# Making the routing gates of two quarters at once and keeping them in DRAM

## The chip, the cores and the metric

The kernel runs on one core of a Trainium2 chip. Its engines are TensorE (PE in the profile; PEld is its weight load), VectorE (DVE), ScalarE (ACT), GpSimd (POOL) and SyncE (SP). They run side by side and wait for one another by semaphores; each takes its own instructions in the order in which they are written. The metric is the time of one execution on the device in microseconds (us), lower is better.

## The reference

The reference is one inference step of a two-layer decoder for 288 tokens (256 of a prompt, 32 of eight samples), width 1024. Each layer has a mixer (a gated MLP in the first, dilated attention in the second) and then a PEER block. The PEER block is where the change lies and where most of the time goes. For each token and each of 8 heads it picks 16 of 16384 experts by two sets of 128 keys, weighs them by a softmax g, and sums their outputs:

```python
    expert = e1 * N_KEYS + e2
    g = jax.nn.softmax(top_s, axis=-1)
    a = jnp.einsum('td,thkd->thk', h, u_tab[expert]).astype(jnp.float32)
    coef = (g * jax.nn.gelu(a)).astype(h.dtype)
    return jnp.einsum('thk,thkd->td', coef, v_tab[expert])
```

## The kernel before

The kernel gathers no experts. It computes GELU(U h) for all 16384 experts, multiplies the result C by a gate that is zero for experts that were not picked, and multiplies by all of V. Tokens are the 288 columns of every product. The 128x128 experts are cut by their second key into four quarters of 32 keys (`EQ`). C of a quarter is 128 x 32 x 288, so 32 rows of 288 tokens per partition, and there are two buffers for it, `C[:, q % 2]`.

**Products in three parts.** A weight block comes from DRAM into a ring (SP's queue). ScalarE copies each half block of 128x1024 rounded to fp32r (`w_hi`, L1094) and VectorE subtracts to get the rest (`w_lo`, L1547). TensorE sums three matmuls, high x high, high x low and low x high (L691, L692, L697 in `product`). The same is done with C, as `C_hi` (ScalarE, `upper_C`, L1104) and `C_lo` (VectorE, `lower_C`, L1602), in eight chunks (`CCHUNKS`: 1, 2, 3, 4, 4, 5, 6 and 7 of the 32 rows). There is one `C_hi` buffer; `C_lo` lies where C lay.

**Stages.** After U's first quarter, which is done whole, seven stages of 32 halves follow in each layer, the same order on all engines (`STAGES`): U 1, V 0, U 2, V 1, U 3, V 2, V 3. I call U 2 U's third stage, V 1 V's second, V 2 V's third, and V 3 the last. A half is one half block, eight tiles, 24 matmuls. ScalarE makes `w_hi` three halves ahead (`HI_LEAD`), VectorE `w_lo` two (`LO_LEAD`). In a U stage ScalarE does the GELU of half h as soon as that half has ended (L1116), which gives row h of C. In a V stage eight output chunks are each summed over four halves, and VectorE adds them to the residual xT (L1609).

**Gates.** The gates of one quarter are made in 36 groups of 8 tokens. For a group VectorE makes one-hot rows in half precision (`one_hot_group`): which of 32 second keys (L1573), which of 128 first keys (L1577), and the first of these times each of the gate's two parts (L1582). TensorE multiplies them, 8 tokens times 2 parts, 16 matmuls of 32 columns (`gate_groups`, L665), into one of two PSUM banks, and VectorE multiplies that bank into C (`apply_gates`, L1592), and after it makes the one-hots of the group two further on (`LEAD`). So a quarter's gates are applied to C itself, behind the U stage that made it. They are spread over four stages, from `WINDOWS_OF_GATES`: quarter 0 in U 1, 1 in V 0, 2 in V 1, 3 in V 2.

**Splitting C.** When a quarter's gates are all applied, C_hi and C_lo follow. For quarters 1 and 2 this happens in the U stage after it, one chunk per half in halves 0 to 7: ScalarE's `step` of half h does `w_hi` three halves on, the GELU, then C_hi of chunk h. For quarters 0 and 3 no U stage lies between, so it happens at the start of the V stage itself. For quarter 3 C's gates are applied until V's third stage ends, and the C_hi buffer is read until then.

Of the kernel before, what the change touches and what calls it, by code (L numbers as in the profile page):

```python
# [27 lines left out]
F32 = mybir.dt.float32  # L28
# [7 lines left out]
P = 128  # L36
# [25 lines left out]
WINDOWS_OF_GATES = [(0, 15), (3, 15), (0, 15), (0, 15)]  # L62
# [43 lines left out]
STAGES = [("up", 1, 0, None), ("down", 0, 1, (0, [0, 1, 2], {0: [3], 1: [4, 5], 2: [6], 3: [7]})),  # L106
          ("up", 2, None, (1, [], {h: [h] for h in range(8)})), ("down", 1, 2, None),
          ("up", 3, None, (2, [], {h: [h] for h in range(8)})), ("down", 2, 3, None),
          ("down", 3, None, (3, [0, 1, 2], {0: [3], 1: [4, 5], 2: [6], 3: [7]}))]
# [12 lines left out]
def due(done, of, q):  # L122

    first, last = WINDOWS_OF_GATES[q]
    return min(GR, max(0, (16 * done - first * of) * GR // ((last - first) * of)))


def gated_after(q):


    out = {h: [] for h in range(EQ + 1)}
    for it in range(2):
        for s in range(128):
            for j in range(due(s, 128, q), due(s + 1, 128, q)):
                out[16 * it + s // 8 + 1].append(GR * it + j)
    return out
# [15 lines left out]
def build(nc, i, o):  # L152
    A0, D0 = starts(TO_ACT), starts(TO_DVE)
    with ExitStack() as ctx:
# [41 lines left out]
        hots, hots_at = place("hots", [P, 1664])  # L196
# [56 lines left out]
        here2 = hots[:, 1536:1664].bitcast(F16).rearrange("p (a e t) -> p a e t", a=GT // 2, t=2)  # L253
        C = view(big, 0, 2, EQ, T)

# [67 lines left out]
        gate_full, gate_free = sem("gate_full"), sem("gate_free")  # L323
        dstep = sem("dstep")
# [53 lines left out]
        def _(pool):  # L378
# [30 lines left out]


# [23 lines left out]
            pool.dma_start(o["v_sample"], av[0:NSAMP, 2, :]).then_inc(kv_saved, 16)  # L434
            for c in (0, DC // 2):
                pool.wait_ge(h_ready, 4 * DC + c + DC // 2)
                pool.dma_start(o["yT"][:, c:c + DC // 2, :], hT[:, c:c + DC // 2, :]).then_inc(out_done, 16)
# [6 lines left out]
        def _(pe):  # L444
# [177 lines left out]
            def peer(layer):  # L622
# [30 lines left out]
                def gate_groups(q, done, of, it):  # L653


                    if q is None:
                        return
                    nth = layer * NQ + q
                    for j in range(due(done, of, q), due(done + 1, of, q)):
                        pe.wait_ge(hot_ready, it * GR + (nth * NGG + j + 1))  # L660

                        pe.wait_ge(gate_free, it * GR + (nth * NGG + j - 1 + CREDIT))
                        for t in range(GT):
                            for c in range(GATE_PARTS):
                                g = pe.matmul(ps[:, 6 + j % 2, t * EQ:(t + 1) * EQ], hot1[:, j % RH, t // 2, :, t % 2],  # L665
                                              hot2[:, j % RH, c, t // 2, :, t % 2], start=(c == 0), stop=(c == GATE_PARTS - 1))
                        g.then_inc(gate_full, 1)
# [48 lines left out]
                def down(q, gates=None):  # L716
# [4 lines left out]
                    with pe.Fori(0, 2) as it:  # L721
                        for h in range(16):
# [4 lines left out]
                            for t in range(8):  # L727
                                e = (h % 4) * 8 + t
                                for k, (e0, _) in enumerate(CCHUNKS):
                                    if dc == 0 and e == e0:  # L730
                                        pe.wait_ge(C_lo_made, c0 + k + 1)
                                last = product(ps[:, 4 + dc % 2, 0:T], h, t, C_hi[:, e, :], C_lo[:, q % 2, e, :],
                                               e == 0, e == EQ - 1)
                                if e == EQ - 1:
                                    last.then_inc(dve_full, 1)
                                gate_groups(gates, h * 8 + t, 128, it)
                    state["half"] += EQ
# [6 lines left out]
                up(1, 0)  # L744
                down(0, 1)
                up(2)
                down(1, 2)
                up(3)
                down(2, 3)
# [237 lines left out]
        def _(act):  # L987
# [80 lines left out]
            def peer(layer):  # L1068
# [28 lines left out]
                def gates_applied(q):  # L1097
                    act.wait_ge(gate_free, (layer * NQ + q + 1) * NGG + CREDIT)
                    if q:
                        act.wait_ge(dve_full, D0[f"V{layer}"] + q * DC)  # L1100
# [5 lines left out]
                def up(nth, q, split=None):  # L1106
# [11 lines left out]
                    if split is not None:  # L1118
                        gates_applied(split)
                    for h in range(8):  # L1120
                        step(h)
                        if split is not None:
                            upper_C(split, CCHUNKS[h:h + 1])
# [4 lines left out]
                def down(nth, split=None):  # L1128
# [4 lines left out]
                    if split is not None:  # L1133
# [4 lines left out]
                        n = 1  # L1138
                    for k in range(n, 8):
                        upper_part(k0 + k)  # L1140
                    left = min(EQ, SPLIT - k0)
                    with act.Fori(1, left // 8) as it:
# [129 lines left out]
        def _(dve):  # L1272
# [84 lines left out]
            dve.engine_nop().then_inc(gate_free, CREDIT)  # L1357
            dve.wait_ge(consts_loaded, 16 * 3)
# [83 lines left out]
            def peer(layer):  # L1442
# [121 lines left out]
                def one_hot_group(q, j):  # L1564


                    s = j % RH
                    tok = slice(j * GT, (j + 1) * GT)
                    pairs = GT // 2
                    before = (layer * NQ + q) * NGG + j  # L1570
                    if before:
                        dve.wait_ge(hot_ready, before)
                    step(dve.tensor_tensor(here2, iota_twice[:, q * EQ:(q + 1) * EQ, :].unsqueeze(1).broadcast_to(  # L1573
                                               (P, pairs, EQ, 2)),
                                           halves[:, 1, tok].rearrange("p (a t) -> p a t", t=2).unsqueeze(2).broadcast_to(
                                               (P, pairs, EQ, 2)), ALU.is_equal))
# [4 lines left out]
                    for c in range(GATE_PARTS):  # L1581
                        last = dve.tensor_tensor(hot2[:, s, c], here2,  # L1582
                                                 parts[:, c, tok].rearrange("p (a t) -> p a t", t=2).unsqueeze(2)
                                                 .broadcast_to((P, pairs, EQ, 2)), ALU.mult)
                    last.then_inc(hot_ready, 1)

                def apply_gates(q, j):

                    dve.wait_ge(gate_full, (layer * NQ + q) * NGG + j + 1)
                    dst = C[:, q % 2, :, j * GT:(j + 1) * GT]  # L1590
                    src = ps[:, 6 + j % 2, 0:GT * EQ].rearrange("p (t e) -> p e t", t=GT)
                    dve.scalar_tensor_tensor(out=dst, in0=src, scalar=1.0 / GATE_SCALE, in1=dst,  # L1592
                                             op0=ALU.mult, op1=ALU.mult).then_inc(gate_free, 1)
                    if j + LEAD < NGG:
                        one_hot_group(q, j + LEAD)
# [14 lines left out]

                for nth, (kind, q, gates, lows) in enumerate(STAGES):

                    if gates is not None:
                        for j in range(LEAD):
                            one_hot_group(gates, j)
                        dve.wait_ge(act_free, A0[f"U{layer}"] + (gates + 1) * EQ)
                        made = gated_after(gates)
                    if lows is not None:
                        dve.wait_ge(gate_free, (layer * NQ + lows[0] + 1) * NGG + CREDIT)
                        lower_C(lows[0], lows[1])  # L1620
                    for h in range(EQ):
# [4 lines left out]
                        if gates is not None:  # L1626
                            for j in made[h]:
                                apply_gates(gates, j)
                        if kind == "down" and h % 4 == 3:
# [186 lines left out]
```

## Time and profile before

| what | value |
|---|---|
| median of three runs | 2396.37 us (2395.57 to 2397.67) |
| the profiled execution | 2394.41 us, span 2392.6 us |
| TensorE busy | 97% of the span, 19577 matmuls |
| VectorE busy | 65% |
| ScalarE busy | 35% |
| DMA queue of SP | 324.16 MB, 39.7% of the 16 engines |

The span runs from the first to the last instruction; the execution's own time lies around it. A matmul's end is modelled and matmuls overlap, so the step from one start to the next is read for the pace, not the length of one. The chain of waits says what ended last; the timeline gives, behind an instruction, the time its engine was idle before it and who ended that.

### The profile page before, as it was taken

To read this page: it belongs to the slowest core of one execution; us is meant where nothing else is said; L and a number is where in the kernel's file an instruction comes from. 1 tells how busy PE (TensorE), PEld (TensorE's weight loads), DVE (VectorE), ACT (ScalarE), POOL (GpSimd) and SP (SyncE) were. 2 spreads that over 40 slices of the span, in tenths; PEclk is the share of its full clock that TensorE was granted. 3 is DMA by queue.
4 is the path that set the end of the run, shared out by engine and by line. 5 is a ranking of instruction groups with operands and counts; after the bars stand their busy time and mean duration, and the time that the engine had idled before them with its cause. 6 is when DMAs were issued, how large, how long until landed. Compare 5 with 4: busy or idle time off the path is not lost.

```text
span 2392.6 us, 47473 instructions
## 1 busy us (share of the span) xinstructions
PE 2322.0 (97%) x19577; PEld 2167.2 (91%) x19577; DVE 1565.7 (65%) x3539; ACT 843.9 (35%) x1131; POOL 55.7 (2%) x95
## 2 busy tenths in 40 slices
PE   7999999999999999999999999999999999999996
PEld 5889878989999999998987697799899999999996
DVE  5566598788755864686423368977877388548743
ACT  4534212342253244324323231133424422542432
POOL 1000000000000000002031000000000000000000
PEclk9999999999999999999999999999999999999998
DMA  5434333433444444446484243434344444444341
GB/s 206 163 106 159 124 131 134 142 137 127 141 160 157 141 149 167 143 142 215 163 245 132 86 141 124 141 131 137 124 140 157 161 147 137 168 162 141 125 157 71
DMA packets 51513, 349.02 MB, mean 146 GB/s; under 512 B 6368, under 2 KB 6384, under 8 KB 11664
## 3 DMA queue, kind: packets, MB, share of 16 engines
q1 hardware_dynamic: 44928, 324.16, 39.7%
q0 software_dynamic: 6448, 22.96, 3.1%
q8 instruction: 95, 1.56, 0.3%
q14 instruction: 42, 0.34, 0.0%
HBM read 342.83 MB, written 4.26 MB: 145 GB/s over the span
## 4 chain that ended last, share of the span: by engine, by line
PE 94%; ACT 3%; DVE 2%; issue 1%; DMA 0%; POOL 0%; DVEq 0%; ACTq 0%; POOLq 0%
PE ps L691 21%; PE ps L697 20%; PE ps L692 19%; PE ps L681 10%; PE ps L665 5%; PE ps L904 1%; ACT C_hi L1104 1%; PE ps L538 1%; PE ps L539 1%; PE ps L540 1%; PE ps L579 1%; PE ps L826 1%; PE ps L802 1%; PE ps L583 1%; PE ps L581 1%; PE ps L634 1%
## 5 line engine op out<-in xcount | busy, mean ns | idle before, releaser
L1547 DVE TENSOR_TENSOR w_lo<-ring,w_hi 128x1024 fp32r<-128x1024 f32 x448 | 544.6, 1222 | 278.6 <-ACT w_hi L1094 268.8
L1094 ACT ACTIVATE w_hi<-ring 128x1024 fp32r<-128x1024 f32 x448 | 473.6, 1057 | 634.3 <-PE ps L692 633.1
L691 PE MATMUL ps<-C_hi,w_hi 128*128 128x288 f32 x2048 | 626.5, 306 | 20.8 <-DVE C_lo L1602 20.3
L697 PE MATMUL ps<-C_hi,w_lo 128*128 128x288 f32 x2048 | 607.1, 296 | 0.0
L692 PE MATMUL ps<-C_lo,w_hi 128*128 128x288 f32 x2048 | 606.2, 296 | 0.0
L691 PE MATMUL ps<-h_hi,w_hi 128*128 128x288 f32 x1536 | 460.2, 300 | 0.0
L692 PE MATMUL ps<-h_lo,w_hi 128*128 128x288 f32 x1536 | 453.4, 295 | 0.0
L697 PE MATMUL ps<-h_hi,w_lo 128*128 128x288 f32 x1536 | 452.1, 294 | 0.0
L691 PEld LDWEIGHTS ps<-C_hi,w_hi 128*128 128x128 f32 x2048 | 386.5, 189 | 26.6 <-DVE C_lo L1602 20.0
L692 PEld LDWEIGHTS ps<-C_lo,w_hi 128*128 128x128 f32 x2048 | 388.3, 190 | 0.0
L697 PEld LDWEIGHTS ps<-C_hi,w_lo 128*128 128x128 f32 x2048 | 386.9, 189 | 0.0
L697 PEld LDWEIGHTS ps<-h_hi,w_lo 128*128 128x128 f32 x1536 | 289.3, 188 | 0.0
L692 PEld LDWEIGHTS ps<-h_lo,w_hi 128*128 128x128 f32 x1536 | 288.6, 188 | 0.1
L691 PEld LDWEIGHTS ps<-h_hi,w_hi 128*128 128x128 f32 x1536 | 287.9, 187 | 0.1
L681 PE MATMUL ps<-hT,ring 128*128 128x288 f32 x1024 | 249.3, 406 | 1.5 <-issue 1.5
L681 PEld LDWEIGHTS ps<-hT,ring 128*128 128x128 f32 x1024 | 194.2, 190 | 55.4 <-issue 1.9
L1116 ACT ACTIVATE big<-ps 128x288 f32 (+1 forms) x192 | 79.0, 411 | 347.9 <-PE ps L697 347.9
L1577 DVE TENSOR_TENSOR hots<-iota_twice,halves 128x1024 f16<-128x1024 f16 x288 | 197.3, 685 | 0.0
L665 PE MATMUL ps<-hots 128*128 128x32 f16 x4608 | 163.6, 177 | 0.0
L1609 DVE TENSOR_TENSOR xT<-xT,ps 128x288 f32<-128x288 f32 x64 | 29.1, 454 | 193.4 <-PE ps L697 193.4
L665 PEld LDWEIGHTS ps<-hots 128*128 128x128 f16 x4608 | 134.9, 97 | 21.3
L1582 DVE TENSOR_TENSOR hots<-hots,parts 128x256 f16<-128x256 f16 x576 | 140.3, 285 | 0.0
(250 smaller groups left out, 2474.8 us busy)
## 6 DMA issues: line engine op xcount, KB each, us to landing
ring<-in_U SPq DMA_DIRECT2D x128, 1024.0 KB, 4.8
ring<-in_V SPq DMA_DIRECT2D x128, 1024.0 KB, 4.9
ring<-in_peer_q SPq DMA_DIRECT2D x16, 1024.0 KB, 4.8
ring<-in_w_in_v SPq DMA_DIRECT2D x8, 1024.0 KB, 6.0
ring<-in_w_in_u SPq DMA_DIRECT2D x8, 1024.0 KB, 4.8
ring<-in_w_out SPq DMA_DIRECT2D x8, 1024.0 KB, 4.9
big<-in_cache POOLq DMA_DIRECT2D x16, 512.0 KB, 6.4
big<-in_cache POOLq DMA_DIRECT2D x48, 128.0 KB, 6.7
```

The costliest lines, as they stand in the source:

```text
L538: one = pe.matmul(out, ew_hi[:, h % HI_SLOTS, at], eh_hi[:, c, :], start=(c == 0), stop=False)
L665: g = pe.matmul(ps[:, 6 + j % 2, t * EQ:(t + 1) * EQ], hot1[:, j % RH, t // 2, :, t % 2], hot2[:, j % RH, c, t // 2, :, t % 2], start=(c = ...
L681: last = pe.matmul(ps[:, j % 4, 0:T], ring[:, r, at:at + P], hT[:, c, :], start=(c == 0), stop=(c == DC - 1))
L691: one = pe.matmul(out, w_hi[:, h % HI_SLOTS, at], hi, start=start, stop=False)
L692: two = pe.matmul(out, w_hi[:, h % HI_SLOTS, at], lo, start=False, stop=False)
L697: return pe.matmul(out, w_lo[:, h % (2 * R), at], hi, start=False, stop=stop)
L1094: act.activation(w_hi[:, k % HI_SLOTS, :], ring[:, bl % R, (k % 2) * HBLK:(k % 2 + 1) * HBLK], ACT.Copy).then_inc(hi_made, 1)
L1116: act.activation(C[:, q % 2, e, :], ps[:, h % 4, 0:T], ACT.Gelu_apprx_tanh).then_inc(act_free, 1)
L1547: dve.tensor_tensor(w_lo[:, n % (2 * R), :], ring[:, n // 2 % R, n % 2 * HBLK:(n % 2 + 1) * HBLK], w_hi[:, n % HI_SLOTS, :], ALU.subtract) ...
L1577: dve.tensor_tensor(hot1[:, s], iota_twice[:].unsqueeze(1).broadcast_to((P, pairs, NK, 2)), halves[:, 0, tok].rearrange("p (a t) -> p a t" ...
L1582: last = dve.tensor_tensor(hot2[:, s, c], here2, parts[:, c, tok].rearrange("p (a t) -> p a t", t=2).unsqueeze(2) .broadcast_to((P, pairs, ...
L1609: dve.tensor_tensor(xT[:, dc, :], xT[:, dc, :], ps[:, 4 + dc % 2, 0:T], ALU.add).then_inc(dve_free, 1)
```

## The change

The gates of quarters 2 and 3 are now made together, in groups whose second keys are 64 in place of 32. There are three sets of 36 groups per layer: `FIRST` (quarter 0, in U 1) and `SECOND` (quarter 1, in V 0) as before, and the last set, 28 groups of it in U's third stage (`LAST_UP`: 14 in each 16 halves) and 8 in the first 12 halves of V's second (`LAST_DOWN`). A gate matmul of that set has 64 columns and fills a whole PSUM bank. C of quarters 2 and 3 isn't there yet, so ScalarE copies the bank to SBUF (`gates_go_out`), two groups to a piece of 128x1024, and POOL stores each piece in DRAM (`kept`, 18 pieces per layer of 512 KB). When all are stored, POOL loads them back by quarter, 18 loads of 256 KB each, into four slots (`keep_gates`); stores and loads use the same SBUF. VectorE multiplies them into C (`apply_kept`), quarter 2 in halves 17 to 28 of V's second stage, quarter 3 in halves 2 to 19 of V's third.

So quarter 3 is gated well before V's third stage ends. The last stage's C_hi chunks 0 to 5 are made in halves 29 to 31 of it, each chunk when the last output chunk has read these rows of C_hi; chunks 6 and 7 follow when it has ended. C_lo chunks 0 to 4 are written in halves 30 and 31, the others in the last stage.

The core of the diff (the one-hots' operands and the wait counts are left out):

```diff
-WINDOWS_OF_GATES = [(0, 15), (3, 15), (0, 15), (0, 15)]
+FIRST = (0, 0, GR, (0, 15))
+SECOND = (1, 0, GR, (3, 15))
+LAST_UP = (2, 0, 14, (0, 15))
+LAST_DOWN = (2, 28, 8, (0, 12))
...
+          ("up", 2, LAST_UP, (1, [], {h: [h] for h in range(8)}), None),
+          ("down", 1, LAST_DOWN, None, (2, {17 + p * 2 // 3: [] for p in range(NPIECES)})),
+          ("up", 3, None, (2, [], {h: [h] for h in range(8)}), None),
+          ("down", 2, None, (3, [], {30: [0, 1, 2], 31: [3, 4]}), (3, {2 + p: [] for p in range(NPIECES)})),
+          ("down", 3, None, (3, [], {0: [5], 1: [6], 2: [7]}), None)]
...
+            def keep_gates(layer):
+                for n in range(NPIECES):
+                    pool.wait_ge(gates_moved, layer * NGG + 2 * n + 2 + CREDIT)
+                    pool.dma_start(kept[layer, n], gates_go[:, n % 2].rearrange("p e t -> p (e t)")).then_inc(
+                        gates_saved[n % 2], 16)
+                for k in range(2):
+                    pool.wait_ge(gates_saved[k], 16 * (layer + 1) * NPIECES // 2)
+                for n in range(2 * NPIECES):
+                    half, p = n // NPIECES, n % NPIECES
+                    if n >= IN_SLOTS:
+                        pool.wait_ge(gates_used, layer * 2 * NPIECES + n - IN_SLOTS + 1)
+                    pool.dma_start(gates_come[:, n % IN_SLOTS].rearrange("p e t -> p (e t)"),
+                                   kept[layer, p][:, half * EQ * 2 * GT:(half + 1) * EQ * 2 * GT]).then_inc(
+                                       gates_back[n % IN_SLOTS], 16)
...
+                def gates_go_out(j):
+                    n = layer * NPIECES + j // 2
+                    act.wait_ge(gate_full, (layer * SETS + 2) * NGG + j + 1)
+                    if j % 2 == 0 and n >= 2:
+                        act.wait_ge(gates_saved[n % 2], 16 * (n // 2))
+                    act.activation(gates_go[:, n % 2, :, j % 2 * GT:(j % 2 + 1) * GT],
+                                   ps[:, 6 + j % 2, :].rearrange("p (t e) -> p e t", t=GT),
+                                   ACT.Copy, scale=1.0 / GATE_SCALE).then_inc(gates_moved, 1)
...
+                    if gates == LAST_UP:
+                        made = gated_after(gates)
+                        for h in range(EQ):
+                            for j in made[h]:
+                                gates_go_out(j)
+                            step(h)
+                            upper_C(split, CCHUNKS[h:h + 1])
...
+                            at = {29: (0, 3), 30: (3, 5), 31: (5, 6)}.get(h)
+                            if at:
+                                if h == 29:
+                                    gates_applied(3)
+                                act.wait_ge(halves_begun, layer * SPLIT + nth * EQ + h + 1)
+                                upper_C(3, CCHUNKS[at[0]:at[1]])
...
+                def apply_kept(q, p):
+                    n = 2 * NPIECES * layer + (q - 2) * NPIECES + p
+                    dve.wait_ge(gates_back[n % IN_SLOTS], 16 * (n // IN_SLOTS + 1))
+                    dst = C[:, q % 2, :, 2 * p * GT:2 * (p + 1) * GT]
+                    dve.tensor_tensor(dst, dst, gates_come[:, n % IN_SLOTS], ALU.mult).then_inc(gates_used, 1)
```

Line numbers move: L1094, L1104, L1547, L1573, L1577, L1582, L1602, L665 and L691 of before are L1155, L1177, L1659, L1688, L1692, L1697, L1726, L719 and L745.

VectorE, early in U's third stage of layer 0, before: the steps of halves 1 to 3, each `w_lo` and then `C_lo` of one chunk of quarter 1.

```order
L1602 TENSOR_TENSOR C_lo<-big,C_hi 128x576 [waits C_hi_made]
L1547 TENSOR_TENSOR w_lo<-ring,w_hi 128x1024 [waits hi_made]
L1602 TENSOR_TENSOR C_lo<-big,C_hi 128x864 [waits C_hi_made]
L1547 TENSOR_TENSOR w_lo<-ring,w_hi 128x1024 [waits hi_made]
L1602 TENSOR_TENSOR C_lo<-big,C_hi 128x1152 [waits C_hi_made]
```

The same place now (`hots` holds the one-hots; the 128x512 rows are those of 64 second keys).

```order
L1726 TENSOR_TENSOR C_lo<-big,C_hi 128x576 [waits C_hi_made]
L1659 TENSOR_TENSOR w_lo<-ring,w_hi 128x1024 [waits hi_made]
L1726 TENSOR_TENSOR C_lo<-big,C_hi 128x864 [waits C_hi_made]
L1688 TENSOR_TENSOR hots<-iota_twice,halves 128x512 [waits hot_ready,gate_full]
L1692 TENSOR_TENSOR hots<-iota_twice,halves 128x1024
L1697 TENSOR_TENSOR hots<-hots,parts 128x512 [waits dstep]
L1697 TENSOR_TENSOR hots<-hots,parts 128x512
L1659 TENSOR_TENSOR w_lo<-ring,w_hi 128x1024 [waits hi_made]
L1726 TENSOR_TENSOR C_lo<-big,C_hi 128x1152 [waits C_hi_made]
```

The one-hots of the set's third group (those of the first two stand ahead of the stage) come behind C_lo of chunk 2 (128x864); those of the fourth behind chunk 3, and so on to chunk 7.

TensorE in half 3 of this stage now; before there were products alone.

```order
L760 REGISTER_ALU [waits lo_made]
L745 MATMUL ps<-h_hi,w_hi 128x288 [waits act_free]
L746 MATMUL ps<-h_lo,w_hi 128x288
L751 MATMUL ps<-h_hi,w_lo 128x288
L745 MATMUL ps<-h_hi,w_hi 128x288
L746 MATMUL ps<-h_lo,w_hi 128x288
L751 MATMUL ps<-h_hi,w_lo 128x288
L708 REGISTER_ALU
L716 REGISTER_ALU [waits hot_ready]
L719 MATMUL ps<-hots 128x64 [waits gates_moved]
L719 MATMUL ps<-hots 128x64 x15
```

The third group stands behind two of the half's eight tiles; in halves 4 to 8 a group stands behind 3, 3, 4, 4 and 5.

ScalarE from V's third stage to the last, layer 0, before: C_hi begins when the stage has ended (`dve_full`) and all gates are applied.

```order
L1104 ACTIVATE C_hi<-big 128x288 [waits dve_full,gate_free]
L1104 ACTIVATE C_hi<-big 128x576
L1104 ACTIVATE C_hi<-big 128x864
L1104 ACTIVATE C_hi<-big 128x1152
L1094 ACTIVATE w_hi<-ring 128x1024 [waits halves_begun,landed1]
L1104 ACTIVATE C_hi<-big 128x1152
L1104 ACTIVATE C_hi<-big 128x1440
L1104 ACTIVATE C_hi<-big 128x1728
L1104 ACTIVATE C_hi<-big 128x2016
```

The same place now.

```order
L1177 ACTIVATE C_hi<-big 128x288 [waits halves_begun,gates_used]
L1177 ACTIVATE C_hi<-big 128x576
L1177 ACTIVATE C_hi<-big 128x864
L1155 ACTIVATE w_hi<-ring 128x1024 [waits halves_begun,landed0]
L1177 ACTIVATE C_hi<-big 128x1152 [waits halves_begun]
L1177 ACTIVATE C_hi<-big 128x1152
L1155 ACTIVATE w_hi<-ring 128x1024 [waits halves_begun,landed1]
L1177 ACTIVATE C_hi<-big 128x1440 [waits halves_begun]
L1177 ACTIVATE C_hi<-big 128x1728 [waits dve_full]
L1177 ACTIVATE C_hi<-big 128x2016
```

Only the last two chunks still wait for the stage's end.

## Rows read from the trace of the kernel before

**Rows 1.** The page: busy time by engine, chain of waits, costliest groups.

```profile
PE 2322.0 (97%) x19577; PEld 2167.2 (91%) x19577; DVE 1565.7 (65%) x3539; ACT 843.9 (35%) x1131; POOL 55.7 (2%) x95
...
PE 94%; ACT 3%; DVE 2%; issue 1%; DMA 0%; POOL 0%; DVEq 0%; ACTq 0%; POOLq 0%
...
L1547 DVE TENSOR_TENSOR w_lo<-ring,w_hi 128x1024 fp32r<-128x1024 f32 x448 | 544.6, 1222 | 278.6 <-ACT w_hi L1094 268.8
...
L665 PE MATMUL ps<-hots 128*128 128x32 f16 x4608 | 163.6, 177 | 0.0
```

**Rows 2.** Windows (U 2, V 1, V 2 with V 3 in both layers): length, busy, clock, DMA.

```profile
652.08:754.48 102.40, 102.40 (x771) 102.40 (x770) 52.07 (x49) 51.94 (x71) 0.00 (x0) 1.00 0.48 164
754.48:874.79 120.31, 120.31 (x1346) 117.55 (x1345) 93.79 (x211) 34.25 (x33) 0.00 (x0) 1.00 0.42 140
977.20:1206.39 229.19, 224.36 (x2114) 220.36 (x2113) 145.54 (x264) 73.32 (x70) 12.61 (x20) 0.99 0.50 167
2140.82:2369.37 228.55, 223.03 (x2114) 218.77 (x2112) 142.98 (x257) 73.33 (x70) 0.00 (x0) 1.00 0.39 134
```

**Rows 3.** Timeline of TensorE, one gate group: start, length, engine, line, tiles, count.

```profile
1093.15 0.57 PE L665 MATMUL ps<-hots 128*128 128x32 f16 x16
```

**Rows 4.** Timeline of TensorE, first and last of four gaps, last stage, layer 0.

```profile
1098.23 0.37 PE L691 MATMUL ps<-C_hi,w_hi 128*128 128x288 f32 x1 [1.25 <-DVE C_lo L1602]
...
1110.70 0.40 PE L691 MATMUL ps<-C_hi,w_hi 128*128 128x288 f32 x1 [1.96 <-DVE C_lo L1602]
```

**Rows 5.** Groups by line and form, ScalarE: busy us, mean ns, idle before.

```profile
L1104 ACT ACTIVATE C_hi<-big 128x2016 fp32r<-128x2016 f32 x8 | 15.1, 1883 | 0.0
L1104 ACT ACTIVATE C_hi<-big 128x1728 fp32r<-128x1728 f32 x8 | 13.1, 1642 | 0.0
L1186 ACT ACTIVATE big<-ps 128x512 f32<-128x512 f32 x24 | 12.6, 598 | 39.6 <-PE ps L768 39.6
```

**Rows 6.** Timeline, U 2, halves 2 to 3: first product, GELU of half 2.

```profile
661.68 0.30 PE L691 MATMUL ps<-h_hi,w_hi 128*128 128x288 f32 x1
...
661.88 0.41 ACT L1116 ACTIVATE big<-ps 128x288 f32<-128x288 f32 x1 [1.27 <-PE ps L697]
```

**Rows 7.** Timeline of VectorE in U 2: C_lo of chunks 2 to 7.

```profile
663.13 1.06 DVE L1602 TENSOR_TENSOR C_lo<-big,C_hi 128x864 fp32r<-128x864 f32 x1 [1.54 <-ACT C_hi L1104]
...
666.57 1.36 DVE L1602 TENSOR_TENSOR C_lo<-big,C_hi 128x1152 fp32r<-128x1152 f32 x1 [1.24 <-ACT C_hi L1104]
...
669.77 1.36 DVE L1602 TENSOR_TENSOR C_lo<-big,C_hi 128x1152 fp32r<-128x1152 f32 x1 [0.70 <-ACT C_hi L1104]
...
673.21 1.66 DVE L1602 TENSOR_TENSOR C_lo<-big,C_hi 128x1440 fp32r<-128x1440 f32 x1 [0.94 <-ACT C_hi L1104]
...
676.66 1.96 DVE L1602 TENSOR_TENSOR C_lo<-big,C_hi 128x1728 fp32r<-128x1728 f32 x1 [0.66 <-ACT C_hi L1104]
...
680.10 2.26 DVE L1602 TENSOR_TENSOR C_lo<-big,C_hi 128x2016 fp32r<-128x2016 f32 x1 [0.34 <-ACT C_hi L1104]
```

**Rows 8.** Timeline of VectorE, U 1: one group's one-hots and the next's first.

```profile
520.69 0.28 DVE L1573 TENSOR_TENSOR hots<-iota_twice,halves 128x256 f16<-128x256 f16 x1
520.89 0.68 DVE L1577 TENSOR_TENSOR hots<-iota_twice,halves 128x1024 f16<-128x1024 f16 x1
521.49 0.49 DVE L1582 TENSOR_TENSOR hots<-hots,parts 128x256 f16<-128x256 f16 x2
522.01 0.29 DVE L1573 TENSOR_TENSOR hots<-iota_twice,halves 128x256 f16<-128x256 f16 x1
```

**Rows 9.** Windows soon after the last stage began, layers 0 and 1; clock third last.

```profile
1111.81:1115.22 3.41, 3.41 (x17) 3.34 (x16) 2.14 (x1) 1.06 (x1) 0.00 (x0) 0.54 0.99 333
...
2274.09:2284.09 10.00, 9.13 (x67) 8.89 (x68) 6.22 (x6) 2.12 (x2) 0.00 (x0) 1.00 0.34 124
```

**Rows 10.** DMA issues of POOL: size, median us to landing.

```profile
big<-in_cache POOLq DMA_DIRECT2D x48, 128.0 KB, 6.7
...
mid<-in_dist POOLq DMA_DIRECT2D x1, 768.0 KB, 12.8
```

More of the change, by code:

```diff
@@ L119, with due, gated_after @@
 MEAN_BANK = {1: 7, 2: 3, 3: 3, 4: 3, 5: 7}
[L122 to L128, printed above, removed]
+def due(done, of, gates):
+    _, _, per, (first, last) = gates
+    return min(per, max(0, (16 * done - first * of) * per // ((last - first) * of)))
+def gated_after(gates):
     out = {h: [] for h in range(EQ + 1)}
-    for it in range(2):
+    first, per = gates[1], gates[2]
+    for it in range(1 if gates == LAST_DOWN else 2):
         for s in range(128):
-            for j in range(due(s, 128, q), due(s + 1, 128, q)):
-                out[16 * it + s // 8 + 1].append(GR * it + j)
+            for j in range(due(s, 128, gates), due(s + 1, 128, gates)):
+                out[16 * it + s // 8 + 1].append(first + per * it + j)
     return out
@@ L195, in build @@
         gains, _ = place("gains", [P, 6, DC])
-        hots, hots_at = place("hots", [P, 1664])
+        hots, hots_at = place("hots", [P, 2304])
         work = at_address("work", hots_at, [P, 5632])
@@ L720, in down, with half_of_stage @@
                     c0 = (layer * NQ + q) * len(CCHUNKS)
[L721 removed]
+                    def half_of_stage(it, gates):
                         for h in range(16):
@@ L736, in down @@
                                 gate_groups(gates, h * 8 + t, 128, it)
+                    if gates == LAST_DOWN:
+                        half_of_stage(0, gates)
+                        half_of_stage(1, None)
+                    else:
+                        with pe.Fori(0, 2) as it:
+                            half_of_stage(it, gates)
                     state["half"] += EQ
@@ L1119, in up @@
                         gates_applied(split)
+                        if split:
+                            act.wait_ge(dve_full, D0[f"V{layer}"] + split * DC)
+                    gates = STAGES[nth][2]
+                    if gates == LAST_UP:
[5 more added lines that the diff above has]
+                            upper_C(split, CCHUNKS[h:h + 1])
+                        for j in made[EQ]:
+                            gates_go_out(j)
+                        return
                     for h in range(8):
@@ L1132, in down @@
                     n = 0
-                    if split is not None:
+                    if split == 0:
                         gates_applied(split)
@@ L1138, in down @@
                         n = 1
+                    if split == 3:
+                        act.wait_ge(dve_full, D0[f"V{layer}"] + 3 * DC)
+                        upper_C(split, CCHUNKS[6:])
+                    if nth == 3:
+                        made = gated_after(LAST_DOWN)
+                        for h in range(EQ):
+                            for j in made[h]:
+                                gates_go_out(j)
+                            upper_part(k0 + h)
+                        return
                     for k in range(n, 8):
@@ L1562, in peer, with one_hot_group @@
                         link(dve.tensor_tensor(slots[:, 2, :], slots[:, 2, :], parts[:, c, :], ALU.subtract))
-                def one_hot_group(q, j):
+                def one_hot_group(gates, j):
+                    q = gates[0]
+                    k0, k1 = (q * EQ, (q + 1) * EQ) if q < 2 else (2 * EQ, 4 * EQ)
+                    here, second = (here2, hot2) if q < 2 else (here2_two, hot2_two)
                     s = j % RH
```

117 lines of the change are left out of this document (79 added, 38 removed).

## The prediction

> **What bounds the kernel now.** I read the page first: TensorE is busy 97% of the span, VectorE 65%, ScalarE 35%, and the chain of waits lies on TensorE for 94% [rows 1]. So the question is only what TensorE itself has to do, and where it stands still. Second, the windows by stage. A stage without gates lasts 102.40 us for 768 products, 0.133 us each; the same kind of stage with the 36 gate groups of one quarter lasts 120.31 us [rows 2]. VectorE and ScalarE are busy only 52 us in the stage without gates, so work added to them there is hidden, unless TensorE has to wait for one particular result. Third, the timeline around the places where such results are handed over: this decides the forecast.
>
> **Gate groups on TensorE.** The 36 groups cost 120.31 - 102.40 = 17.91 us [rows 2], 0.497 us each. Before, the last two quarters have 72 groups per layer, 35.8 us. Now 36 groups of 16 matmuls make both, with 64 columns each in place of 32. No row has a 64-column gate matmul. In the trace 16 starts with 32 columns fill 0.57 us, of which the last matmul's own time is 0.177 [rows 1, 3]: (0.57 - 0.177) / 15 = 26 ns from start to start. A product with 288 columns takes 133 ns, 0.463 ns per column, so 64 columns at that rate are 29.6 ns. At 32 columns the same rate would give 15 ns and the row shows 26, so something other than columns holds the short ones; I take the larger of the two, 29.6 ns, since it lies nearest to the 32-column row. A group is then 0.497 + 16 x 0.0036 = 0.555 us, 36 of them 20.0 us, and the saving is 15.8 us per layer, **31.6 us** in all. Bounds: 64 columns at the price of 32 save 35.8 us; a straight line through (32, 26) and (288, 133) gives 39.4 ns, a group of 0.71 us and 20.5 us; a doubled group saves nothing.
>
> The Trainium skill (TensorE: Matmul & The Clock Gate, section Back-to-back issue gap) puts everything from 1 to 64 columns at one floor of about 60 cycles. The 26 ns at 32 columns agree; no run here has shown 64. By that rule the saving would be the upper bound, 35.8 us, in place of the line's 20.5.
>
> **The last stage's start.** In the third and the last stage of V together, 229.19 us in layer 0 and 228.55 in layer 1 [rows 2], two stages of 102.40 and one quarter's gates make 222.7; 6.5 and 5.85 us are lost at the last stage's start. In layer 0 these are four gaps, the first of 1.25 us and the last of 1.96, each ended by VectorE's low part of C [rows 4]. After the change chunks 0 to 5 of C_hi (19 of 32 rows) are made before the third stage ends. Chunks 6 and 7 follow it, and with ScalarE's 1.64 and 1.88 us [rows 5], one w_hi, and on VectorE one w_lo ahead of each chunk, chunk 6 comes about 0.2 us late and chunk 7 about 0.9. So 1.1 us stays, and 5.4 + 4.75 = **10.1 us** goes. Bounds: 8 and 12.4.
>
> **The new wait in U's third stage.** Here the change costs. This stage now has 28 of the gate groups, one in each of halves 1 to 14 and 17 to 30, and it keeps what it had: the split of the second quarter's C, one chunk per half in halves 0 to 7. VectorE's order is what matters: in step h it makes w_lo, then C_lo of chunk h, and only then the one-hots of the gate group that TensorE meets in half h + 1. C_lo of chunk h waits for C_hi, which ScalarE makes behind the GELU of half h, so after half h has ended. TensorE meanwhile goes two to five tiles into half h + 1 and stands at the gate group. LEAD = 2 covers the first two groups alone; the groups of halves 3 to 8 are caught.
>
> Worked out from before: half 3 starts at 661.68, the first product in [rows 6], and a half is 102.40 / 32 = 3.20 us, so the ends of halves 2 to 7 are 661.68, 664.88, 668.08, 671.28, 674.48 and 677.68. C_lo of chunks 2 to 7 ends (start plus length) at 664.19, 667.93, 671.13, 674.87, 678.62 and 682.36 [rows 7], that is 2.51, 3.05, 3.05, 3.59, 4.14 and 4.68 us after those ends. This is a chain of GELU, C_hi and C_lo (the GELU of half 2 begins 0.20 us after that half's end, at 661.88 [rows 6]); both engines wait for it, so it holds after the change as well. Then the one-hots: a group takes 1.32 us from one to the next (520.69 to 522.01 [rows 8]), with 0.20 us for a 256-wide piece and 0.60 for the 1024-wide; a line through them puts a 512-wide one at 0.33, three of them add 0.39, so 1.71 us; I add 0.1 for the hand-over. TensorE has in the meantime done 2, 3, 3, 4, 4 and 5 tiles of 0.40 us. The stalls: 2.51 + 1.81 - 0.8 = 3.5; 3.05 + 1.81 - 1.2 = 3.65, twice; 3.59 + 1.81 - 1.6 = 3.8; 4.14 + 1.81 - 1.6 = 4.35; 4.68 + 1.81 - 2.0 = 4.5. Together 23.4 us per layer, **46.8 us** in all. From half 9 on nothing is split, VectorE has 1.22 [rows 1] + 1.71 us of work per half of 3.75, and the waits end. Bounds by the one-hots (1.32, and all three narrow pieces doubled, about 2.0): 42 and 50 us.
>
> **The clock.** Gaps of this length bring TensorE to its low level. Where the last stage of layer 0 begins, with the four gaps above, the granted clock stands at 0.54 of full in a stretch of 3.41 us soon after; layer 1's like place stays at 1.00 [rows 9]. (The share is the 1.2 GHz level with a little of the other at the edge.) One such stretch costs (1 - 0.54) x 3.41 = 1.6 us where TensorE works in it. The new stalls are single gaps of 3.5 to 4.5 us, so I let each draw one: 12 x 1.6 = **19 us**. Bounds: none, and all of TensorE's work between two stalls at half rate. That work is 0.555 us of gates and the rest of the half, 27 tiles of 0.40 over the six, so 14 us per layer, 28 in all.
>
> The Trainium skill (same page, section HAM oscillation) says that matmul bursts parted by waits fall back to the half clock at every burst. Layer 0's row agrees, layer 1's does not. By the rule all twelve stalls pay.
>
> **Costed at nothing.** ScalarE's copy of a gate bank is like its 598 ns for 128x512 [rows 5], one per half in a stage where ScalarE is busy half of the time [rows 2], and a group needs only the bank of two groups before. VectorE's multiplication moves to 36 per layer from SBUF; it lies in V stages with room for 1.22 + 1.5 x 0.7 us per 3.2 us half. 18 stores of 512 KB and 36 loads of 256 KB per layer go on POOL's queue, which has nothing else there; DMA is at 0.39 to 0.50 of its time there [rows 2]. If that cover went, the third rival shows the price.
>
> **Sum.** The profiled execution took 2394.41 us (span 2392.6): 2394.4 - 31.6 - 10.1 + 46.8 + 19 = 2418.5. It was 2.0 us under the median, so **2420.5 us**, slower by 24.
>
> **Rivals.**
> 1. *Faster: the one-hots are in time.* TensorE would have to meet the group no sooner than VectorE is ready, which is so only if C_lo came 3.5 us earlier. For it speaks that VectorE is idle half of the stage, against it that the engine works in order and C_lo stands ahead. Without stalls: 2396.4 - 31.6 - 10.1 = 2355 us.
> 2. *Not slower: the stalls come at full clock, and 64 columns cost what 32 cost.* The place is the same; it decides whether the gaps bring the low level at all, as layer 1's did not. 2396.4 - 35.8 - 10.1 + 46.8 = 2397 us, no change.
> 3. *Much slower: the way through DRAM is late.* In V's second stage the loads have four slots and are wanted at 1.5 per half, one in 2.1 us. At 6.7 us from issue to landing [rows 10] a slot turns in about 7, 1.75 per load: enough. At the 12.8 us of the slowest row it is 3.2 per load, 18 of them 18 x 1.07 = 19 us late; w_lo is made two halves, 6.4 us, ahead, so TensorE waits some 13 us per layer: 2420.5 + 26 = 2446 us.
>
> **How the numbers follow.** Stalls with a low clock 0.74, rival 1 0.09, rival 2 0.08, rival 3 0.09. A measurement tells 0.2% (4.8 us) from no change. Faster: rival 1 and the edge of the forecast where all savings are at their best and the clock holds, 0.11; same: mostly rival 2, 0.08; slower 0.81. Within the forecast the clock (0 to 28) and the 64 columns (20.5 to 35.8) move it from about 2397 to 2441; I leave out rival 1 and the upper part of rival 3: 2397 to 2443.
>
> **What would show it.** TensorE's gate matmuls in U's third stage preceded six times per layer by gaps of 3.5 to 4.5 us that VectorE's one-hots end; the stage at about 102.4 + 28 x 0.555 + 23 + 10 = 151 us; stretches of half clock in it; V's second stage at 102.4 + 8 x 0.555 = 107; V's third at 102.4; gaps at the last stage's start under 1.5 us in sum. The forecast is wrong if that stage stays near 118 us, or if TensorE waits for w_lo in V's second stage.

## The result and the profile after

The changed kernel takes 2421.04 us (median of 4 runs, 2418.63 to 2421.86) against 2396.49 for the kernel before beside it (4 runs, 2395.57 to 2397.67): a ratio of 1.0101, 95% interval 1.0086 to 1.0116. It is slower by 24.6 us; 2420.5 was forecast. Its profiled execution took 2420.36 us, span 2418.6.

The page of the changed kernel, in the same order as [rows 1]: busy time, the granted clock in 40 slices, the chain by engine, and three of its groups of instructions.

```profile
PE 2313.9 (96%) x18425; PEld 2164.4 (89%) x18425; DVE 1504.6 (62%) x3179; ACT 880.2 (36%) x1203; POOL 113.5 (5%) x203
...
PEclk9999999999979999999999999999998999999998
...
PE 91%; DVE 3%; ACT 3%; issue 2%; DMA 0%; POOL 0%; DVEq 0%; ACTq 0%; POOLq 0%
...
L1659 DVE TENSOR_TENSOR w_lo<-ring,w_hi 128x1024 fp32r<-128x1024 f32 x448 | 544.5, 1222 | 308.6 <-ACT w_hi L1155 292.8
...
L719 PE MATMUL ps<-hots 128*128 128x32 f16 (+1 forms) x3456 | 131.5, 184 | 40.8 <-DVE hots L1697 40.8
```

TensorE has 1152 fewer matmuls and is busy 8 us less in a span that is 26 us longer. The last row says where it stands: 40.8 us of idle time ahead of gate matmuls, all ended by the one-hots. Before, that group had 0.0 [rows 1]. Apart from the last slice, which stands at 8 before the change too, the clock falls in two places, to 0.7 and 0.8: these are U's third stages of the two layers. The view of the waits gives the count and the longest (us in total, times, longest):

```profile
PE ps L719 <- DVE hots L1697: 40.8, 12, 4.2
...
DVE C_lo L1726 <- ACT C_hi L1177: 79.4, 32, 5.6
```

Twelve waits, six per layer. The windows by stage answer to [rows 2]: U's third, V's second, V's third with the last of layer 0, and the first and the last of these again in layer 1 (length, then busy time of TensorE, its weight load, VectorE, ScalarE and POOL, then granted clock, DMA share and GB/s).

```profile
652.84:803.90 151.06, 131.33 (x1218) 128.36 (x1217) 98.36 (x161) 65.70 (x99) 7.47 (x14) 0.90 0.45 160
803.90:910.14 106.24, 106.24 (x898) 105.61 (x897) 61.72 (x81) 38.62 (x41) 13.92 (x26) 1.00 0.68 234
1012.53:1218.40 205.87, 205.15 (x1539) 204.69 (x1538) 103.44 (x110) 73.33 (x70) 20.08 (x34) 1.00 0.62 204
1827.65:1978.85 151.20, 130.13 (x1219) 127.16 (x1217) 98.25 (x161) 65.77 (x99) 7.46 (x14) 0.91 0.45 160
2187.47:2393.36 205.89, 205.19 (x1538) 204.61 (x1536) 100.84 (x103) 73.36 (x70) 7.52 (x14) 1.00 0.48 166
```

U's third stage grew from 102.40 to 151.06 us, and V's second stage and the third with the last became shorter. In the timeline from half 2 to half 3 of that stage one sees the chain that the forecast described (start, length, engine, line, operation, count; in brackets the idle time before, and who ended it):

```profile
663.78 0.41 ACT L1189 ACTIVATE big<-ps 128x288 f32<-128x288 f32 x1 [1.34 <-PE ps L751]
664.09 0.92 ACT L1177 ACTIVATE C_hi<-big 128x864 fp32r<-128x864 f32 x1
...
665.04 1.06 DVE L1726 TENSOR_TENSOR C_lo<-big,C_hi 128x864 fp32r<-128x864 f32 x1 [2.10 <-ACT C_hi L1177]
666.01 0.42 DVE L1688 TENSOR_TENSOR hots<-iota_twice,halves 128x512 f16<-128x512 f16 x1
666.35 0.68 DVE L1692 TENSOR_TENSOR hots<-iota_twice,halves 128x1024 f16<-128x1024 f16 x1
666.95 0.75 DVE L1697 TENSOR_TENSOR hots<-hots,parts 128x512 f16<-128x512 f16 x2
667.62 1.22 DVE L1659 TENSOR_TENSOR w_lo<-ring,w_hi 128x1024 fp32r<-128x1024 f32 x1
667.84 0.65 PE L719 MATMUL ps<-hots 128*128 128x64 f16 x16 [3.29 <-DVE hots L1697]
```

GELU of half 2, C_hi of chunk 2, C_lo of chunk 2, the one-hots, and only then the gate group: TensorE has been idle for 3.29 us. VectorE itself was idle for 2.10 us just before, waiting for C_hi, with the one-hots' inputs long ready behind it in its order. The other five groups of the layer:

```profile
676.73 1.03 PE L719 MATMUL ps<-hots 128*128 128x64 f16 x16 [3.05 <-DVE hots L1697]
...
685.37 0.66 PE L719 MATMUL ps<-hots 128*128 128x64 f16 x16 [3.44 <-DVE hots L1697]
...
694.48 1.03 PE L719 MATMUL ps<-hots 128*128 128x64 f16 x16 [3.27 <-DVE hots L1697]
...
704.26 1.03 PE L719 MATMUL ps<-hots 128*128 128x64 f16 x16 [3.37 <-DVE hots L1697]
...
714.59 1.03 PE L719 MATMUL ps<-hots 128*128 128x64 f16 x16 [3.31 <-DVE hots L1697]
```

Layer 1 has six such gaps too, the shortest and the longest of them:

```profile
1871.31 1.03 PE L719 MATMUL ps<-hots 128*128 128x64 f16 x16 [2.93 <-DVE hots L1697]
...
1890.66 0.65 PE L719 MATMUL ps<-hots 128*128 128x64 f16 x16 [4.15 <-DVE hots L1697]
```

Groups at the low clock take 1.03 us, the others 0.65 to 0.70. Two of the stage's low stretches, as windows:

```profile
669.38:672.80 3.42, 3.42 (x16) 3.42 (x16) 0.00 (x0) 0.66 (x2) 0.00 (x0) 0.50 0.00 0
693.28:700.10 6.82, 5.62 (x36) 5.62 (x37) 2.21 (x4) 1.51 (x2) 0.00 (x0) 0.50 0.08 32
```

In layer 0 there are six of them, three of 3.41 and three of 6.83 us; in layer 1 six as well, four of 3.41 and two of 6.83.

### The profile page after: what moved, and what is told of

Its sections match the earlier page's. It is cut to its first block, busy times and chain, and to the rows that moved or that the text cites. A ratio compares the mean times of both kernels' runs of the same rounds, so it can differ in the third digit from the quotient of the medians.

```text
span 2418.6 us, 44912 instructions
## 1 busy us (share of the span) xinstructions
PE 2313.9 (96%) x18425; PEld 2164.4 (89%) x18425; DVE 1504.6 (62%) x3179; ACT 880.2 (36%) x1203; POOL 113.5 (5%) x203
## 3 DMA queue, kind: packets, MB, share of 16 engines
q8 instruction: 98, 1.61, 0.3%
## 4 chain that ended last, share of the span: by engine, by line
PE 91%; DVE 3%; ACT 3%; issue 2%; DMA 0%; POOL 0%; DVEq 0%; ACTq 0%; POOLq 0%
PE ps L745 20%; PE ps L746 19%; PE ps L751 19%; PE ps L735 10%; PE ps L719 4%; ACT C_hi L1177 1%; PE ps L965 1%; PE ps L584 1%; PE ps L586 1%; PE ps L585 1%; PE ps L625 1%; PE ps L887 1%; PE ps L863 1%; PE ps L627 1%; PE ps L629 1%
## 5 line engine op out<-in xcount | busy, mean ns | idle before, releaser
L1659 DVE TENSOR_TENSOR w_lo<-ring,w_hi 128x1024 fp32r<-128x1024 f32 x448 | 544.5, 1222 | 308.6 <-ACT w_hi L1155 292.8
L1155 ACT ACTIVATE w_hi<-ring 128x1024 fp32r<-128x1024 f32 x448 | 473.8, 1058 | 529.4 <-PE ps L746 520.9
L745 PE MATMUL ps<-C_hi,w_hi 128*128 128x288 f32 x2048 | 614.1, 300 | 11.8 <-DVE C_lo L1726 11.4
L745 PE MATMUL ps<-h_hi,w_hi 128*128 128x288 f32 x1536 | 474.2, 309 | 0.0
L746 PE MATMUL ps<-h_lo,w_hi 128*128 128x288 f32 x1536 | 462.7, 301 | 0.0
L745 PEld LDWEIGHTS ps<-C_hi,w_hi 128*128 128x128 f32 x2048 | 386.2, 189 | 15.5 <-DVE C_lo L1726 11.8
L746 PEld LDWEIGHTS ps<-h_lo,w_hi 128*128 128x128 f32 x1536 | 297.9, 194 | 0.1
L745 PEld LDWEIGHTS ps<-h_hi,w_hi 128*128 128x128 f32 x1536 | 297.7, 194 | 0.1
L1189 ACT ACTIVATE big<-ps 128x288 f32<-128x288 f32 (+1 forms) x192 | 79.0, 412 | 417.6 <-PE ps L751 417.6
L719 PE MATMUL ps<-hots 128*128 128x32 f16 (+1 forms) x3456 | 131.5, 184 | 40.8 <-DVE hots L1697 40.8
L719 PEld LDWEIGHTS ps<-hots 128*128 128x128 f16 x3456 | 108.4, 98 | 58.6 <-issue 43.6
L1692 DVE TENSOR_TENSOR hots<-iota_twice,halves 128x1024 f16<-128x1024 f16 x216 | 147.8, 684 | 0.0
L1726 DVE TENSOR_TENSOR C_lo<-big,C_hi 128x288 fp32r<-128x288 f32 (+3 forms) x64 | 86.1, 1355 | 79.5 <-ACT C_hi L1177 79.4
```

The lines of the kernel that those rows point to most:

```text
L719: g = pe.matmul(ps[:, 6 + j % 2, t * keys:(t + 1) * keys], hot1[:, j % RH, t // 2, :, t % 2], second[:, j % RH, c, t // 2, :, t % 2], star ...
L745: one = pe.matmul(out, w_hi[:, h % HI_SLOTS, at], hi, start=start, stop=False)
L746: two = pe.matmul(out, w_hi[:, h % HI_SLOTS, at], lo, start=False, stop=False)
L1155: act.activation(w_hi[:, k % HI_SLOTS, :], ring[:, bl % R, (k % 2) * HBLK:(k % 2 + 1) * HBLK], ACT.Copy).then_inc(hi_made, 1)
L1189: act.activation(C[:, q % 2, e, :], ps[:, h % 4, 0:T], ACT.Gelu_apprx_tanh).then_inc(act_free, 1)
L1659: dve.tensor_tensor(w_lo[:, n % (2 * R), :], ring[:, n // 2 % R, n % 2 * HBLK:(n % 2 + 1) * HBLK], w_hi[:, n % HI_SLOTS, :], ALU.subtract) ...
```

## The experiments

**Chunks of C in every second half.** The changed kernel splits one chunk of the second quarter's C in each of halves 0 to 7 on VectorE. Here it is every second half; ScalarE's order stays.

```diff
-          ("up", 2, LAST_UP, (1, [], {h: [h] for h in range(8)}), None),
+          ("up", 2, LAST_UP, (1, [], {2 * h: [h] for h in range(8)}), None),
```

> Theory (C_lo of chunk h, which must wait for the end of half h, stands ahead of the one-hots on VectorE, and TensorE pays for it): with C_lo of chunk k moved from step k to step 2k its C_hi is long made, nothing on VectorE waits, the six gaps per layer go and with them the stretches at the low clock. U's third stage falls from 151 to 102.4 + 28 x 0.57 = 118.4 us in both layers, the time from 2421 to 2421 - 2 x 32.7 = 2356 us (2352 to 2361), faster than before by 40. Rival (VectorE has too much to do in this stage): 32 w_lo of 1.22, 28 one-hot groups of 1.61 and 14.5 us of C_lo are the same work as in the changed kernel; if the sum were the limit, the stage would stay near 150 us and the time near 2420.

Measured: 2353.97 us (5 runs, 2350.25 to 2354.82), ratio to before 0.9816 (0.9803 to 0.983). Its windows of U's third stage, V's second, and V's third with the last in layer 0, and of U's third in layer 1:

```profile
653.01:771.26 118.25, 118.25 (x1218) 116.22 (x1217) 97.34 (x161) 65.75 (x99) 7.47 (x14) 1.00 0.57 204
771.26:877.50 106.24, 106.24 (x898) 105.61 (x897) 61.76 (x81) 38.61 (x41) 13.91 (x26) 1.00 0.70 234
979.89:1185.75 205.86, 205.14 (x1538) 204.68 (x1537) 103.41 (x110) 73.37 (x70) 20.08 (x34) 1.00 0.61 204
1795.03:1913.28 118.25, 118.25 (x1219) 116.22 (x1217) 97.34 (x161) 65.79 (x99) 7.46 (x14) 1.00 0.57 204
```

And its timeline at C_lo of chunks 2 and 3 and at the first group that stood still in the changed kernel:

```profile
664.56 0.66 PE L719 MATMUL ps<-hots 128*128 128x64 f16 x16
...
667.79 1.05 DVE L1726 TENSOR_TENSOR C_lo<-big,C_hi 128x864 fp32r<-128x864 f32 x1
...
675.56 1.35 DVE L1726 TENSOR_TENSOR C_lo<-big,C_hi 128x1152 fp32r<-128x1152 f32 x1
```

No bracket behind any of the three: chunk 2 comes when its C_hi has been there for some time, VectorE doesn't wait, and TensorE doesn't either. The stage has no idle time and no low clock; the two V windows are those of the changed kernel to 0.01 us. So the whole loss of the change sits in one line of a table, and both the stall and the low clock hang on it. This version beats both kernels.

**One-hots ahead of C_lo.** The other way to part the two: the chunks stay where they are, and in this stage the one-hots (they are made in `apply_gates`) go ahead of C_lo in VectorE's step.

```diff
-                        if lows is not None:
+                        if lows is not None and nth != 2:
                             lower_C(lows[0], lows[2].get(h, []))
                         if gates is not None:
                             for j in made[h]:
                                 apply_gates(gates, j)
+                        if lows is not None and nth == 2:
+                            lower_C(lows[0], lows[2].get(h, []))
```

> The same work in the same halves, only the one-hots ahead of C_lo within a step of U's third stage. Theory: the one-hots of a group then wait for C_lo of the chunk before, one half earlier; the end of that C_lo (1.97, 2.51, 3.05, 3.05, 3.59, 4.14 and 4.68 us after the half before) plus w_lo 1.22 and one-hots 1.61 less a half of 3.77 and the tiles done leave gaps of 0.2 to 1.3 us, seven per layer, 5.6 us in sum and little or no low clock: about 2356 + 11 = 2367 us (2363 to 2376). Rival (VectorE's load): halves 2 to 7 hold 1.22 + 1.61 + 1.06 to 2.26 us per half of 3.77, the same as in the changed kernel; if that were the limit the time would stay near 2421.

Measured: 2361.1 us (2358.29 to 2363.35), ratio 0.985 (0.9835 to 0.9865). The direction is as expected, and the loss is smaller than the expected range of 2363 to 2376 allowed: the stage takes 121.95 us, 3.7 more than in the first experiment, with four gaps per layer rather than seven (0.67, 0.95, 0.29 and 0.76 us in layer 0). These are the first two, the second ended by ScalarE's copy of the gate bank:

```profile
673.83 0.65 PE L719 MATMUL ps<-hots 128*128 128x64 f16 x16 [0.67 <-DVE hots L1697]
...
682.87 0.65 PE L719 MATMUL ps<-hots 128*128 128x64 f16 x16 [0.95 <-ACT mid L1171]
```

The same instructions in another order take back 60 of the 67 us between the changed kernel and the first experiment. So it is the place of C_lo in the queue, not the amount of VectorE's work.

**The waits filled.** To part the wait from the clock, TensorE here does 20 products into an unused PSUM bank ahead of each of the six groups; nothing reads them. The wait as such stays, since the one-hots come no earlier. The core of the edit (left out: the stage's loop over two times 16 halves is written out, so that only the first 16 are filled, and TensorE waits once, ahead of the stage, until that bank is free):

```diff
...
+                                if filled and 3 <= h <= 8 and due(s, 128, gates) < due(s + 1, 128, gates):
+                                    for k in range(FILL):
+                                        at = slice(k % DC * P, (k % DC + 1) * P)
+                                        pe.matmul(ps[:, 4, 0:T], w_hi[:, h % HI_SLOTS, at], h_hi[:, k % DC, :],
+                                                  start=True, stop=True)
...
```

> The changed kernel, but TensorE does 20 extra products into a PSUM bank that nothing reads, 2.7 us at full clock, ahead of each of the six gate groups that wait. The waits stay, TensorE is busy in them. Theory (two terms: the wait, and a low clock that follows it): the stretches at half clock in U's third stage go, the stage falls from 151 to 102.4 + 16.0 + 22.8 = 141 us, the time from 2421 to about 2401 us (2397 to 2406). Rival (the low clock falls into the wait and costs nothing, all of the 33 us is wait): the stage stays at 151 us and the time at 2421 or above.

Measured: 2401.11 us (10 runs, 2396.7 to 2404.67), ratio 1.0018 (1.0008 to 1.0027). U's third stage in both layers:

```profile
651.62:792.58 140.96, 135.21 (x1336) 132.21 (x1337) 97.66 (x160) 65.77 (x99) 7.49 (x14) 1.00 0.47 172
1817.00:1957.97 140.97, 135.22 (x1336) 132.23 (x1337) 97.65 (x160) 65.83 (x99) 7.49 (x14) 1.00 0.47 172
```

240 products more, and 20 us faster: the clock stays at full. What is left between groups is 0.56 to 1.54 us, and it draws no low clock. Against 118.25 the wait alone costs 140.96 - 118.25 = 22.7 us per layer; against 151.06 the clock costs 10.1.

**C_hi of the last stage late again.** From the first experiment, with the gates in DRAM as they are, but C_hi and C_lo of the last stage made at its start as before the change. The table of stages (ScalarE's own lines, which go back in the same way, are left out):

```diff
...
-          ("down", 2, None, (3, [], {30: [0, 1, 2], 31: [3, 4]}), (3, {2 + p: [] for p in range(NPIECES)})),
-          ("down", 3, None, (3, [], {0: [5], 1: [6], 2: [7]}), None)]
+          ("down", 2, None, None, (3, {2 + p: [] for p in range(NPIECES)})),
+          ("down", 3, None, (3, [0, 1, 2], {0: [3], 1: [4, 5], 2: [6], 3: [7]}), None)]
...
```

> As the kernel with the late split, but the last stage's C_hi and C_lo are made as before the change, after V's third stage has ended. Theory: the last stage's start costs 6.5 us in layer 0 (with one stretch of low clock) and 5.85 in layer 1 again in place of about 1.1 each, so 10 us more than the kernel with the late split, about 2366 us. Rival (the early chunks only move the wait into V's third stage, where ScalarE's w_hi falls behind): no difference between the two.

Measured: 2364.76 us (2363.29 to 2367.1), ratio 0.9868 (0.9853 to 0.9883), 10.8 us over the first experiment. V's third stage with the last, both layers:

```profile
978.25:1188.72 210.47, 205.05 (x1539) 203.43 (x1538) 103.76 (x110) 73.31 (x70) 20.13 (x34) 1.00 0.59 199
2124.28:2336.28 212.00, 207.84 (x1538) 206.16 (x1536) 101.16 (x103) 73.36 (x70) 7.53 (x14) 0.99 0.47 161
```

4.6 and 6.1 us over 205.86, where 5.4 and 4.75 had been forecast: the gaps of [rows 4] are back in layer 0 (the first 1.18 us, the longest 1.95), but the stretch of low clock now lies in layer 1. In sum the early C_hi is worth what it was forecast to be, apart from the gates, and the gates by themselves are worth the rest.

**Two slots for the loads.** The third rival turned on the way through DRAM. To see how much room it has, the loads get two slots in place of four.

```diff
-IN_SLOTS = 4
+IN_SLOTS = 2
```

> The kernel with the late split, but two slots in place of four for the gates that come back from DRAM. A slot's turn in the changed kernel's trace: 0.55 us to issue, 4.7 to land, 0.68 to multiply, about 6.0 us. With four slots that is 1.5 us per load, less than the 2.13 us in which V's second stage wants one, so VectorE never waits (theory: the third rival had a margin of 30%). With two it is 3.0 us per load: 18 loads come 16 us late in V's second stage, w_lo is 6.4 us ahead, so TensorE waits about 9 us per layer there and nowhere else (V's third stage wants one per 3.2 us): 2354 + 18 = 2372 us (2362 to 2380). If the loads' turns did not bind (VectorE makes it up from its idle time without holding w_lo): 2354.

Measured: 2368.66 us (2365.33 to 2370.92), ratio 0.9887 (0.987 to 0.9903). That is 14.7 us over the first experiment, but on another chip, where the kernel before took 2395.46 us in place of 2397.43; each against the kernel before beside it, the difference is 16.7. V's second stage, both layers, and the waits in it (VectorE for the loads, TensorE for w_lo):

```profile
769.07:884.08 115.01, 108.75 (x898) 107.44 (x897) 61.77 (x81) 38.62 (x41) 12.90 (x24) 0.99 0.61 212
1919.30:2034.37 115.07, 110.23 (x899) 108.91 (x897) 61.57 (x81) 38.62 (x41) 12.90 (x24) 0.97 0.61 212
```

```profile
DVE big L1719 <- DMA mid<-kept_gates: 47.5, 19, 4.6
...
PE ps L745 <- DVE w_lo L1659: 11.1, 6, 2.7
```

With two slots this is exactly the third rival: VectorE stands at the load, w_lo stands behind it, TensorE waits. The two stages together are 17.6 us longer than with four slots (106.24 each), 18 were expected. With four slots neither wait is in the profile.

## Why the prediction was right

**The direction and the mechanism.** The step that decided it was the order on VectorE: w_lo, C_lo, one-hots, with C_lo waiting for a GELU that comes only when the half has ended. The timeline shows this chain link by link, and two experiments that change nothing but the place of C_lo (the first two) remove the loss, the second all but 7 us of it.

**The terms.** Forecast beside measured, both layers together:

| term | forecast | measured | from |
|---|---|---|---|
| gates, 72 groups to 36 | -31.6 | -32.27 | first experiment, U's third and V's second stage |
| last stage's start | -10.1 | -10.16 | 205.87 and 205.89 against [rows 2] |
| wait in U's third stage | +46.8 | +45.43 | filled waits less first experiment |
| low clock | +19 | +20.33 | changed kernel less filled waits |
| sum | +24.1 | +23.33 | |

*Gates.* In the first experiment the two stages take 118.25 + 106.24 = 224.49 us, 19.7 over two stages of 102.40; that is 0.547 us per group, against 0.497 before and 0.555 forecast. That this comes so near is in part luck: 102.40 is a U stage without gates, and I took it for a V stage too. V's third stage has no gates now and shows what a V stage takes, 101.54 us in the changed kernel:

```profile
1012.53:1114.07 101.54, 101.54 (x770) 101.54 (x769) 56.38 (x62) 39.40 (x39) 7.51 (x14) 1.00 0.59 202
```

The matmuls with 64 columns in the first experiment (count, us in all, mean ns):

```profile
L719 PE MATMUL ps<-hots 128*128 128x64 f16 x1152 | 47.2, 193 | 0.0
```

Against stages of its own kind, a group of 64 columns costs 15.85 / 28 = 0.566 us in U's third stage and (106.24 - 101.54) / 8 = 0.588 in V's second, and one of 32 columns (120.31 - 101.54) / 36 = 0.521 in V's second before: 0.067 us over 16 matmuls, 4.2 ns each. The starts, read as in [rows 3], say (0.66 - 0.193) / 15 = 31 ns against 26. So 64 columns cost 4 to 5 ns more than 32, against the 3.6 that I took; the straight line through 32 and 288 columns, which gave 13.4 more, was far off. How the first two rows of the table share their 42.4 us rests on the 102.40; their sum does not. The Trainium skill (TensorE: Matmul & The Clock Gate, section Back-to-back issue gap) has one floor for 1 to 64 columns; here 64 columns cost about a sixth more than 32, so the floor does not reach quite so far in this kernel.

*The wait.* Each link could be checked alone. The half of 663.78 - 0.20 = 663.58 ends; C_lo of chunk 2 ends at 665.04 + 1.06 = 666.10, 2.52 later (forecast 2.51); the one-hots take 666.01 to 667.62, 1.61 us (forecast 1.71); the hand-over 0.22 (forecast 0.1). The idle gaps themselves are 3.05 to 3.44 us in layer 0 and 2.93 to 4.15 in layer 1, not 3.5 to 4.5 as I had them: at the low clock TensorE comes later to its group, so part of the wait is spent in slower products. The last two gaps of a layer show it: in layer 0, behind low stretches of 6.83 us, they are 3.37 and 3.31, and in layer 1, behind stretches of 3.41, 4.12 and 4.15. With the clock held at full, wait and fill together come to 22.7 us per layer against 23.4. That is why the single gaps in the changed kernel must not be compared with the forecast one by one, only the sum with the clock: 32.8 us per layer, against 23.4 + 9.5.

*The clock.* Every one of the six stalls of layer 0 has its low stretch, as I had assumed from a single one in [rows 9], and so has every one of layer 1. The six of layer 0 come to 30.7 us; at half rate throughout they would lose 15.4, and 10.1 are lost, 1.7 per stall against 1.6: the rest lies in the waits, where a low clock costs nothing. The Trainium skill (same page, section HAM oscillation) has bursts parted by waits fall back each time; the waits of its example are about 3 to 5 us. For the gaps of 2.93 to 4.15 us this case agrees, twelve of twelve, with 0.90 and 0.91 in the two stages. Shorter gaps went both ways. Those of 0.29 to 1.54 us in the second and third experiment drew no low clock, 1.00. In the fifth, those of 2.29, 2.31 and 2.69 us each had a stretch of 3.41 us at the low level behind them, and those of 1.77 and 1.79 had none. In the fourth, gaps up to 1.95 us left layer 0 at 1.00, and in layer 1 one of 1.18 us had such a stretch behind it (the gap, then the stretch):

```profile
2227.17 0.37 PE L745 MATMUL ps<-C_hi,w_hi 128*128 128x288 f32 x1 [1.18 <-DVE C_lo L1723]
...
2229.11:2232.52 3.41, 3.41 (x13) 3.18 (x14) 3.41 (x4) 3.41 (x4) 0.00 (x0) 0.50 0.71 281
```

So among the shorter gaps the length alone does not say whether the clock falls.

*The cover.* What was costed at nothing cost nothing: V's second stage takes 106.24 us (forecast 107), with no wait for a load in it. The stores land in 2.9 us and the loads in 4.7:

```profile
kept_gates<-mid POOLq DMA_DIRECT2D x36, 512.0 KB, 2.9
...
mid<-kept_gates POOLq DMA_DIRECT2D x72, 256.0 KB, 4.7
```

I had bounded them by 6.7 and 12.8 [rows 10], both too long. But two slots in place of four are too few, as the last experiment shows; three were not run.

**What was not foreseen.** The spans differ by 2418.6 - 2392.6 = 26.0 us, the terms by 23.3. Of the 2.7 left, 2.0 lie behind the last product stage. The window from its end to the end of the span, in the changed kernel:

```profile
2393.36:2418.60 25.24, 4.28 (x17) 2.96 (x16) 7.76 (x14) 4.33 (x7) 1.09 (x2) 0.70 0.12 47
```

The same window of the kernel before:

```profile
2369.37:2392.60 23.23, 4.31 (x18) 2.96 (x16) 7.76 (x14) 4.33 (x7) 1.09 (x2) 0.69 0.13 51
```

The busy times are the same, so the 2 us are not work of an engine. They lie behind the issue of the last store (10.7 us from its end to the end of the span, against 8.6), and all five experiments have them too (10.7 in each). The cause was not tested and stays open. They hardly show in the result because gates and wait came out 2 us better than forecast. That the errors cancel to 0.5 us of the median is luck: for the profiled execution, for which the sum was made, the forecast of 2418.5 is 1.9 us short of 2420.36.

**The rivals.** The first (faster, 2355 us) failed here, but it is the price of the same change without its stall: the first experiment measured 2353.97. The second failed on both its conditions, though the third experiment shows that with the clock held it would have been a draw (1.0018). The third did not come about with four slots and did with two, at 8.8 us per layer.

## What to carry to other kernels

When work is added to an engine that is half idle, look not at its busy share but at what stands ahead of the new work in its order: an instruction there that waits for something late makes everything behind it as late, and here that cost 66 us, while the same work in another order cost TensorE nothing. Moving the waiting instruction to where its input is old took one line of a table. A stall of several microseconds on TensorE also had a price in clock here, 1.7 us on top of 3.8; where the stall stayed, products that nobody reads were worth 20 us in 12 stalls.

## What the runs showed of the hardware

- 64 columns of half precision cost 4 to 5 ns more per matmul than 32 (31 ns against 26 from start to start; 0.588 us per group of 16 against 0.521), not nothing and not in proportion.
- Twelve stalls of 2.93 to 4.15 us each brought TensorE to its 1.2 GHz level, 3.41 or 6.83 us at a time; filled down to 0.56 to 1.54 us they didn't, and 240 idle products made the kernel 20 us faster. Elsewhere one gap of 1.18 us brought the low level and others up to 1.95 didn't.
- A store of 512 KB to DRAM landed in 2.9 us and a load of 256 KB in 4.7 (medians), while weights kept streaming at a DMA share of 0.45 to 0.68.
